# Attention scores: the low-part product contracts over 64 rows instead of 128 rows that are half zero

**Trace summary.** One profiled execution on the slowest core, in us unless ns is written; L12 is line 12 of the kernel. 1 busy time (PEld: TensorE's weight loads), 2 busy tenths in 40 slices (PEclk: granted clock), 3 DMA queues, 4 the chain that ended last, 5 costly groups with the idle time before them and its releaser, 6 DMA issues.

```text
span 813.3 us, 11603 instructions
## 1 busy us (share of the span) xinstructions
PE 755.9 (93%) x4019; PEld 627.0 (77%) x4019; DVE 628.9 (77%) x1454; ACT 310.4 (38%) x686; POOL 313.9 (39%) x375
## 2 busy tenths in 40 slices
PE   3999999999998877778999999999999999999996
PEld 3775788888886766667888888887888888878885
DVE  4517999999998888988899999996667676543343
ACT  6427312131314565567212131315555454422121
POOL 4220222221547656831444444547997700300000
PEclk9899999999999799999999999999999999999998
DMA  6143121111210001040211111110213100022331
GB/s 243 42 126 83 39 53 52 45 47 52 53 39 0 25 4 27 0 118 2 66 53 52 51 41 53 52 52 27 68 37 105 27 1 2 24 97 75 104 104 52
DMA packets 21489, 44.54 MB, mean 55 GB/s; under 512 B 3076, under 2 KB 5816, under 8 KB 21304
## 3 DMA queue, kind: packets, MB, share of 16 engines
q1 hardware_dynamic: 21432, 43.81, 18.3%
HBM read 35.40 MB, written 6.57 MB: 52 GB/s over the span
## 4 chain that ended last, share of the span: by engine, by line
PE 85%; DVE 6%; ACT 4%; issue 3%; DMA 1%; POOL 0%; SPq 0%; DVEq 0%; ACTq 0%
PE psum L855 47%; PE psum L956 11%; PE psum L1014 11%; PE psum L938 5%; PE psum L918 4%; PE psum L921 3%; PE psum L887 3%; DVE probs L1195 2%; DVE small L1143 1%; ACT probsT_B L722 1%; DMA xs<-in_x 1%; DVE psum L1162 1%; DVE small L1186 1%; PE psum L924 1%; PE psum L796 1%
## 5 line engine op out<-in xcount | busy, mean ns | idle before, releaser
L472 POOL TENSOR_TENSOR w_lo<-w_raw,w_hi 128x512 fp32r<-128x512 f32 (+1 forms) x72 | 89.8, 1247 | 250.9 <-ACT w_hi L611 250.4
L1121 DVE MATCH_REPLACE8 score<-top,score 128x384 f32<-128x384 f32 (+2 forms) x192 | 165.7, 876 | 0.0
L1116 DVE MAX8 top<-score 128x8 f32<-128x384 f32 (+2 forms) x192 | 155.6, 879 | 1.1
L611 ACT ACTIVATE w_hi<-w_raw 128x512 fp32r<-128x512 f32 (+1 forms) x72 | 44.2, 615 | 267.1 <-PE psum L855 267.1
L855 PE MATMUL psum<-big_hi,w_hi 128*128 128x512 f32 (+1 forms) x304 | 118.7, 390 | 0.3 <-POOL w_lo L472 0.3
L855 PE MATMUL psum<-big_lo,w_hi 128*128 128x512 f32 (+1 forms) x304 | 118.3, 389 | 0.0
L855 PE MATMUL psum<-big_hi,w_lo 128*128 128x512 f32 (+1 forms) x304 | 118.3, 389 | 0.0
L855 PE MATMUL psum<-w_hi,big_hi 128*128 128x512 f32 x256 | 99.6, 389 | 0.0
L855 PE MATMUL psum<-w_lo,big_hi 128*128 128x512 f32 x256 | 99.6, 389 | 0.0
L855 PE MATMUL psum<-w_hi,big_lo 128*128 128x512 f32 x256 | 99.6, 389 | 0.0
L711 ACT ACTIVATE probs<-psum,small 128x384 f32<-128x384 f32 (+7 forms) x112 | 83.0, 741 | 36.9 <-DVE small L1162 36.6
(11 more groups left out here) (144 smaller groups left out, 1381.5 us busy)
## 6 DMA issues: line engine op xcount, KB each, us to landing
w_raw<-in_w_in SPq DMA_DIRECT2D x64, 256.0 KB, 2.7
xs<-in_x SPq DMA_DIRECT2D x8, 512.0 KB, 7.2
k_high_twice<-k_high_twice SPq DMA_DIRECT2D x16, 256.0 KB, 3.7
xres<-in_x SPq DMA_DIRECT2D x8, 512.0 KB, 3.7
out_y<-y_out SPq DMA_DIRECT2D x16, 256.0 KB, 2.1
w_tail<-in_w_out SPq DMA_DIRECT2D x10, 256.0 KB, 2.6
bias_scratch<-bias_row SPq DMA_DIRECT2D x1, 2304.0 KB
bias<-bias_scratch SPq DMA_DIRECT2D x12, 128.0 KB, 3.0
```

The lines of the kernel that those rows point to most:

```text
L472: pool.tensor_tensor(w_lo[:, r, 0:cols], w_raw[:, r, 0:cols], w_hi[:, r, 0:cols].bitcast(f32), ALU.subtract).then_inc(w_lo_made, 1)
L611: act.activation(w_hi[:, n % SW, 0:cols], w_raw[:, n % SW, 0:cols], ACT.Copy).then_inc(w_hi_made, 1)
L1116: ins = dve.max(top8[:, i - SEL0, :], sc)
L1121: ins = dve.match_replace(sc, top8[:, i - SEL0, :], sc, TAKEN)
```

**Timings so far.**

- time, median of 3: 812.97 us (812.93 to 814.32)
- profiled execution, time: 815.12 us
- its span: 813.3 us
- TensorE matmuls busy: 755.9 us (93%), 4019
- TensorE weight loads busy: 627.0 us (77%)
- VectorE busy: 628.9 us (77%)
- ScalarE busy: 310.4 us (38%)
- GpSimd busy: 313.9 us (39%)
- chain that ended last, TensorE: 85% of the span
- of it L855 (projections): 47%
- of it L956 (weighting), L938 (transposes): 11%, 5%
- of it L918, L921, L924 (scores, mask): 4%, 3%, 1%

**Task.**

```python
# A: differential attention, 4 heads of 2 x 64; B: top-256 sparse attention, 8 heads of 64
def probs(qb, k):
    s = jnp.einsum('bqhd,bkhd->bhqk', qb, k).astype(jnp.float32) * scale + bias
    s = jnp.where(allowed, s, -jnp.inf)
    return jax.nn.softmax(s, axis=-1)
p = probs(qb1, k1) - lam * probs(qb2, k2)          # A, blocks of 128 queries, chunk-causal
...
_, sel = lax.top_k(score, k_sel)                   # B, keys chosen by an indexer
kg = gather(k, sel)
s = jnp.einsum('bqhd,bqkhd->bhqk', qb, kg).astype(jnp.float32) * scale
```

**Modification.** The second score matmul reads only the 64 partitions on which q high and k low lie: partitions 0 to 63 for m = 0, 64 to 127 for m = 1. The low part of the second head's keys goes into the lower half of `kT_r`, where zeros stood, and the two `k1_low` tiles, their clears at the start and the clears of `kT_r` are gone. The DMA scratch in SBUF goes back to its default size. The score matmuls of the 128 stacked rows, the mask product and the order of the work are as before.

```diff
-    k1_low = [place(f"k1_zero_low{b}", [P, SEQ], f32r)[0] for b in range(2)]
...
-            for tile in k1_low:
-                pool.memset(tile[0:HEAD, :].bitcast(f32), 0.0)
...
                 link(rounded(k0[0:HEAD, c], kT[0:HEAD, b, c]))
                 link(rounded(k1[HEAD:P, c], kT[HEAD:P, b, c]))
-                link(rest(k1_low[b % 2][HEAD:P, c], kT[HEAD:P, b, c], k1[HEAD:P, c]))
                 link(rest(kT_r[0:HEAD, b, c], kT[0:HEAD, b, c], k0[0:HEAD, c]))
-                ins = pool.memset(kT_r[HEAD:P, b, c].bitcast(f32), 0.0)
+                ins = rest(kT_r[HEAD:P, b, c], kT[HEAD:P, b, c], k1[HEAD:P, c])
...
+                rows = slice(HEAD * m, HEAD * m + HEAD)
...
-                q, k, low = (qT_r[:, b, :], k0, kT_r[:, b, :]) if m == 0 else (q1, k1, k1_low[b % 2])
+                q, k = (qT_r[:, b, :], k0) if m == 0 else (q1, k1)
...
                     pe.matmul(o, q[:, qt], k[:, c:c + w], start=True, stop=False)
                     near = max(c, length - BAND)
                     banded = masked and near < c + w
-                    ins = pe.matmul(o, q[:, qt], low[:, c:c + w], start=False, stop=not banded)
+                    ins = pe.matmul(o, q[rows, qt], kT_r[rows, b, c:c + w], start=False, stop=not banded)
...
-    nc = bacc.Bacc("TRN2", target_bir_lowering=False, num_devices=1, dynamic_dma_scratch_size=1024)
+    nc = bacc.Bacc("TRN2", target_bir_lowering=False, num_devices=1)
```

More of the change, by code:

```diff
@@ L134, in build @@
     q_part, _ = place("q_part", [HEAD, HALF], f32r, at=o_tmp_at)
-    k1_low = [place(f"k1_zero_low{b}", [P, SEQ], f32r)[0] for b in range(2)]
-    assert top[0] <= nc.sbuf_usable_end, (top[0], nc.sbuf_usable_end)
     w_tail, _ = place("w_tail", [P, 2, WIDTH], f32, at=w_hi_at + 2 * ROW)
```

**Estimate beforehand.** The prediction took both stages to run along TensorE, the differential one with handoff waits. It summed 813 + 13.4 (sparse) + 6.7 (differential) less about 4 us absorbed by waits to 829 us, range 813 to 843.

**After the run.** The edit cost 6.5% of the run time.

The kernel got slower: 872.35 us (median of 10 runs, 859.57 to 887.31) against 813.11 us (812.46 to 814.42), a ratio of 1.0646 with a 95% interval of 1.061 to 1.0683. The ratio leaves the slowest executions out, although their spread is itself part of the finding. The profiled execution took 871.94 us, with a span (first to last instruction) of 870.1 us.

The account below looks back on a forecast made before the run.

Parts of the forecast that it names:

- The sparse stage is bound by TensorE, and what is added goes to the end: Sparse stage: TensorE busy for 162.92 of 169.60 us, so nearly all time added there lengthens the kernel.
- 0.07 us for each change between 128 and 64 rows, 13.4 us in the sparse stage: Sparse-stage score matmuls: 192 changes of row count at 0.07 us each, 13.4 us, nearly all on the path.
- The differential stage adds half of its pauses, 6.7 us, as it has waits to take them up: Differential stage: of the same 13.4 us of pauses, half counts, 6.7 us, since TensorE idles a quarter of the stage.
- Waits absorb another 4 us: Whole kernel: about 4 us of the added time was subtracted from the sum as taken up by waits.
- Fewer GpSimd operations give back 0 to 1 us: GpSimd: dropping 16 clears of 0.52 us and two at the start gains 0 to 1 us; scores wait for exponentials.
- The strongest rival, a change of rows without a pause and 812.5 us: TensorE changes row count without pause, leaving only the GpSimd gain, 812.5 us; no separate chance, within 0.2% had 0.13.

**Why the prediction was wrong.**

The direction was right, but 829 us (813 to 843) was forecast and 872.35 measured. The main cause has two parts. At each change between 128-row and 64-row matmuls the next weights are not loaded ahead, which in the sparse stage costs 23.2 us at full clock. In the differential stage, which grew by 32.0 us, the granted clock fell with these changes from 0.95 to 0.76; at least 19 of its 32 us go with the clock.

**The sparse stage is bound by TensorE, and what is added goes to the end: right.** The 162.92 of 169.60 us given for it were of a window that runs 22.2 us into the output projection; the stage itself has 143.57 of 149.55, which says the same. With the 64-row product in that stage alone the kernel took 835.69 us against 811.96; the stage grew from 149.55 to 172.77 us at full clock.

**0.07 us for each change between 128 and 64 rows, 13.4 us in the sparse stage: too small.** The stage grew by 23.2 us over 192 changes, 0.12 us each. The forecast had worked out 0.12 from the one such place in the trace of before, a 32-row product among 128-row ones, had called it an upper bound and cut it to 0.07 without a measurement. That 0.12 came out to the figure is luck in part, as it is a mean over widths, less what waits took up: between 512-column products a change costs 0.20 us (0.43 against 0.23 from start to start), over a whole step with eight changes 0.17, and with 128 columns 0.12 (from the high product to the matmul behind the low one 0.49 us, 608.32 to 608.81, where it had been 0.25, 574.12 to 574.37). The reason can be read in the weight loads: within one form the next load runs during the present matmul; across a change the loader stood idle for 0.24 us and then loaded for 0.19, so that starts came 0.43 us apart instead of 0.23. With weights of 68 columns, whose load takes 0.13 us, they came 0.37 apart. The Trainium skill (TensorEngine Tiling (Array Packing), Key Properties) says that changing the tiling mode, and not merely the tile, drains TensorE. By that rule the loader must wait for the matmul in flight, and the idle 0.24 us behind 512 columns and 0.19 us behind 384 agree. The trace of before had the sign already: around the 32-row product both loads came late, behind 0.35 and 0.64 us in which the loader did nothing.

```profile
35.48 0.10 PEld L818 LDWEIGHTS psum<-sel,table 32*12 32x12 f32 x2 [0.35 <-issue]
36.22 0.14 PEld L855 LDWEIGHTS psum<-big_hi,w_hi 128*68 128x68 f32 x1 [0.64 <-issue]
```

That it is the change and not the 64-row matmul was shown by putting the low products of a unit behind one another: with the same 64-row products and 128 changes fewer the kernel took 836.61 us.

**The differential stage adds half of its pauses, 6.7 us, as it has waits to take them up: the step that failed.** The waits did take them up in a stretch at full clock: its 10.36 us became 9.89. But where there are more keys the clock fell, to 0.61 in one window and 0.60 in another, and the stage took 162.42 us instead of 130.41. The forecast had nothing for the clock, although that of this stage stood at 0.95 before, 0.76 in its first 28 us. How much of the 32 us is the clock was seen by giving TensorE more to do: with every high score product of the stage done twice and all changes still there the clock was 1.00, and the stage took 143.08 us, 19.3 less, in an execution of 850.86 us. That the changes of form bring the clock down was seen with the low products put behind one another: a third of the changes fewer, and the stage's clock was 0.86. The Trainium skill (TensorE: Matmul & The Clock Gate, Part 1) puts it as "the default state is throttled, and activity releases the throttle". The run with more work agrees. Whether the 64-row form lowers the clock by itself as well isn't shown.

**Waits absorb another 4 us: a term taken without a row for it, and small beside the rest.** In the sparse stage the time in which TensorE was not busy fell from 5.98 to 3.22 us, so at most 2.8 us were taken up there.

The executions of the changed kernel show the two parts as well. The clock ran from 0.929 with a span of 885.1 us to 0.962 with 857.8, so 0.01 of clock was worth about 8.3 us. Carried on to the 0.984 of the kernel before, that gives a span of about 840 us, where the kernel before has 813.3 and the profiled execution after has 870.1: some 26 us for the pauses and some 30 for the clock. This is an estimate, carried 0.022 beyond the runs.

**Fewer GpSimd operations give back 0 to 1 us: no effect was seen.** With its old operations kept and only the matmul changed, the kernel took 872.17 us against 872.35; the executions of either spread by 16 us and more, so a gain of 1 us would not show.

**The strongest rival, a change of rows without a pause and 812.5 us, fell.** The columns stream at the same pace in either form, 0.23 us for 512 of them between two products of the same form, and what changed is that the loads between the forms are not hidden.

What stays open is why the clock falls in one execution more than in another. In the executions of the changed kernel the mean clock varied from 0.929 to 0.962, and with the matmul changed alone one execution lost it in the sparse stage too (0.90, the stage 189.4 us instead of 172.8).

**What to carry to other kernels.**

Half-zero operands can be the cheaper choice: 512 columns took 0.23 us with 128 rows and with 64, but a single matmul of another row count among 128-row ones cost two weight loads that were not made ahead. If short contractions can't be avoided, put them behind one another. And where TensorE waits at handoffs, its slack isn't free for pauses: look at its granted clock there, and ask what they do to it, before counting them as absorbed.

**What the runs showed of the hardware that was not expected.**

In the kernel before, at the same clock of 0.50, 512 columns went by in 0.43 us (267.45 to 267.88), as long as a product and its pause take at full clock.

```profile
268.94 0.28 PEld L917 LDWEIGHTS psum<-kT_r,qT_r 64*128 64x128 f32 x1 [0.44 <-issue]
...
269.66 0.29 PEld L914 LDWEIGHTS psum<-k_high_twice,qT_r 128*128 128x128 f32 x1 [0.44 <-issue]
```

```profile
267.45 0.63 PE L921 MATMUL psum<-kT_r,qT_r 128*128 128x512 f32 x1
267.88 0.63 PE L918 MATMUL psum<-k_high_twice,qT_r 128*128 128x512 f32 x1
```
